# Norming each slot's finished rows inside the expert loop of a decoder layer

## The diff under test

Every list entry now carries its token number, plus 4096 where the token comes up again in a later expert. The token number alone (`routed.tokens`) still steers gathers and scatter-adds; the marked number (`routed.finals`) is out of bounds for rows that are not finished, and a transfer bounded by SEQ - 1 skips these. In each step of the expert loop GpSimd, after the landing of a slot's scatter-add, fetches that slot's finished rows from x2; one step later ScalarE squares them, GpSimd makes the root, VectorE scales, and GpSimd scatters the result to the output. The pass over 16 row tiles, the tables `late_rows` and `row_owner` and the zeroing of the former are gone. For the last two slots the rows are fetched into free weight buffers, summed, normed and scattered; the second-last slot's results are scatter-added to x2 before the last slot's rows are fetched. The cut diff:

```diff
-            sp.wait_ge(owner_set, 1)
-            sp.dma_start(owner.rearrange("(p t) w -> p (t w)", p=P), own[:]).then_inc(rows_set, 16)
-            for rows in (h3, x2, late):
+            for rows in (h3, x2):
...
-                    sp.dma_start(late[bass.ds(row, P), :], zeros[:]).then_inc(rows_set, 16)
...
+                for c in range(2):
+                    dve.tensor_scalar(again[:, c:c + 1], ids[:, c:c + 1], ids[:, 1 - c:2 - c], float(AGAIN), ALU.is_lt, ALU.mult)
...
-            def load_row(t):
-                sp.dma_start(final_row(t), x2[t * P:(t + 1) * P, :]).then_inc(row_in[t], 16)
-            blocks = Blocks(sp, plan)
-            wait_apart(sp, sp_passed, (y_free[0], last * 1))
-            wait_apart(sp, sp_passed, (y_free[1], blocks.before))
-            for t in range(BUFFERS):
-                wait_apart(sp, sp_passed, (lo_done, split(ahead, t)))
-                load_row(t)
-            wait_apart(sp, sp_passed, (gu_used, last * GU + GU))
-            for t in range(BUFFERS, TILES):
-                load_row(t)
-            for t in range(TILES):
-                sp.wait_ge(scaled, t + 1)
-                sp.dma_start(out[0, t * P:(t + 1) * P, :], final_row(t)).then_inc(row_out, 16)
...
+            def add_slot(slot, after, between=None):
                 add(slot, 0, slot + 1)
                 with pool.If(after.had_b == 1):
                     add(slot, 1, after.before)
-                    added(0, slot + 1)
+                if between is not None:
+                    between()
+                added(0, slot + 1)
+                with pool.If(after.had_b == 1):
                     added(1, after.before)
-                with pool.Else():
-                    added(0, slot + 1)
+            def root_final(slot, after):
+                n = snap(pool, slot + 1)
+                wait_apart(pool, pool_passed, (final_squared[0], n))
+                with pool.If(after.had_b == 1):
+                    wait_apart(pool, pool_passed, (final_squared[1], after.before))
+                pool.tensor_scalar(final_root[:], final_ss[:], 1.0 / D, EPS, ALU.mult, ALU.add).then_inc(final_mean, 1)
+                wait_apart(pool, pool_passed, (final_mean, n))
+                pool.tensor_tensor(final_root[:], final_root[:], half[:], ALU.pow).then_inc(final_rooted, 1)
+            def store_final(slot, after):
+                def store(b, count, scaled):
+                    pool.tensor_copy(to_index[b][:], routed.finals[0:(P, NARROW)[b], bass.ds(slot * 2 + b, 1)]).then_inc(to_ready[b], 1)
+                    wait_apart(pool, pool_passed, (to_ready[b], snap(pool, count)), (final_scaled[b], snap(pool, scaled)))
+                    pool.indirect_dma_start(out=out.rearrange("a s d -> (a s) d"),
+                                            out_offset=bass.IndirectOffsetOnAxis(ap=to_index[b][:, :1], axis=0),
+                                            in_=final_to[b][:], in_offset=None, bounds_check=SEQ - 1, oob_is_err=False
+                                            ).then_inc(final_stored[b], 16)
+                if not is_first(slot):
+                    wait_apart(pool, pool_passed, (final_stored[0], snap(pool, slot * 16)))
+                store(0, slot + 1, slot + 1)
+                with pool.If(after.had_b == 1):
+                    store(1, after.before, after.before)
+            def free_final(after):
+                with pool.If(after.had_b == 1):
+                    wait_apart(pool, pool_passed, (final_stored[1], snap(pool, after.before * 16)))
+                    pool.sem_inc(final_free, 1)
+            def fetch(to, index, done):
+                pool.indirect_dma_start(out=to, out_offset=None, in_=x2[:, :],
+                                        in_offset=bass.IndirectOffsetOnAxis(ap=index[:, :1], axis=0),
+                                        bounds_check=SEQ - 1, oob_is_err=False).then_inc(done, 16)
+            def fetch_final(slot, after, between=None):
+                def take(b, count):
+                    pool.tensor_copy(from_index[b][:], routed.finals[0:(P, NARROW)[b], bass.ds(slot * 2 + b, 1)]).then_inc(from_ready[b], 1)
+                    wait_apart(pool, pool_passed, (from_ready[b], snap(pool, count)))
+                    fetch(final_from[b][:], from_index[b], final_in[b])
+                take(0, slot + 1)
+                if between is not None:
+                    between()
+                with pool.If(after.had_b == 1):
+                    wait_apart(pool, pool_passed, (final_free, after.before))
+                    take(1, after.before)
+            def settle(i):
+                done = earlier(pool, i, 2)
+                after = gone(pool, done)
+                if isinstance(i, int) and i < FIRST_FINAL:
+                    add_slot(done, after)
+                    fetch_final(done, after)
+                else:
+                    normed = earlier(pool, i, FIRST_FINAL)
+                    behind_it = gone(pool, normed)
+                    add_slot(done, after, lambda: root_final(normed, behind_it))
+                    store_final(normed, behind_it)
+                    fetch_final(done, after, lambda: free_final(behind_it))
+                return done, after
...
-            def keep_late(b, count):
-                wait_apart(pool, pool_passed, (y_kept[b], snap(pool, count + 1)))
-                pool.indirect_dma_start(out=late[:, :], out_offset=bass.IndirectOffsetOnAxis(ap=fix_index[b][:, :1], axis=0),
-                                        in_=y_sb[b][:], in_offset=None).then_inc(late_out[b], 16)
...
             for k in range(2 * FIXED):
                 index_fix(k, (second_last, last)[k // 2])
+            third_last, after_third = settle(last)
             pool.wait_ge(fix_ready, 2 * FIXED)
-            for b in range(2):
-                pool.indirect_dma_start(out=owner[:, :], out_offset=bass.IndirectOffsetOnAxis(ap=fix_index[2 + b][:, :1], axis=0),
-                                        in_=nobody[0:(P, NARROW)[b]], in_offset=None, bounds_check=SEQ - 1, oob_is_err=False).then_inc(disowned, 16)
-            wait_apart(pool, pool_passed, (lo_done, last * UNITS + UNITS))
-            for k in range(2 * FIXED):
-                gather_rows(fix_row(k), x2, k, fix_in[k])
-            pool.wait_ge(disowned, 32)
-            for b in range(2):
-                gather_rows(fix_out_index[b][:], owner, b, own_in[b])
-            roots(0, 2)
-            keep_late(0, last)
-            with pool.If(after.had_b == 1):
-                keep_late(1, after.before)
-            with pool.Else():
-                pool.sem_inc(late_out[1], 16)
-            roots(2, 6)
-            for b in range(2):
-                pool.wait_ge(late_out[b], 16)
-                pool.sem_inc(late_kept, 1)
-            wait_apart(pool, pool_passed, (x_ps[0], last + 1))
-            wait_apart(pool, pool_passed, (x_ps[1], until.here))
-            for b in range(2):
-                gather_rows(tokens[b][:], late, 2 + b, late_in[b])
-            roots(6, 10)
-            fix_roots(0)
-            roots(10, 13)
-            roots(13, 16)
-            fix_roots(1)
-            for b in range(2):
-                pool.wait_ge(own_in[b], 16)
-            pool.wait_ge(row_out, 16 * TILES)
-            for k in range(2 * FIXED):
-                scatter_fix(k)
+            wait_apart(pool, pool_passed, (lo_done, split(second_last, fix_units - 1)))
+            for k in range(2):
+                fetch(fix_row(k), fix_index[k], fix_in[k])
+            root_final(third_last, after_third)
+            store_final(third_last, after_third)
+            for k in range(2):
+                pool.wait_ge(fix_in[k], 16)
+            add_slot(second_last, after)
+            for k in range(2, 2 * FIXED):
+                fetch(fix_row(k), fix_index[k], fix_in[k])
+            for slot in range(FIXED):
+                fix_roots(slot)
+                for k in range(2 * slot, 2 * slot + 2):
+                    scatter_fix(k)
+            wait_apart(pool, pool_passed, (final_stored[0], second_last * 16))
+            free_final(after_third)
...
+            def square_final(slot, after):
+                n = snap(act, slot + 1)
+                act.wait_ge(final_in[0], snap(act, n * 16))
+                if not is_first(slot):
+                    act.wait_ge(final_stored[0], snap(act, slot * 16))
+                act.activation(final_to[0][:], final_from[0][:], ACT.Square, accum_out=final_ss[:, 0:1]).then_inc(final_squared[0], 1)
+                with act.If(after.had_b == 1):
+                    act.wait_ge(final_in[1], snap(act, after.before * 16))
+                    act.wait_ge(final_squared[0], n)
+                    act.activation(final_to[0][high_part], final_from[1], ACT.Square,
+                                   accum_out=final_ss[high_part, 1:2]).then_inc(final_squared[1], 1)
+            def normed(i):
+                slot = earlier(act, i, FIRST_FINAL)
```

(134 more changed lines are left out.)

105 lines of the change are left out of this document (52 added, 53 removed).

## What the kernel has to compute

```python
x = x + hybrid_mixer(rmsnorm(x, g_mix), ...)
x = x + memory_cross_attention(rmsnorm(x, g_xattn), rmsnorm(mem, g_mem), ...)
x = x + hierarchical_moe(rmsnorm(x, g_ffn), w_grp, b_grp, w_rt, b_rt, w_gate, w_up, w_down)
return rmsnorm(x, g_final)

def rmsnorm(x, g):
    return x * rsqrt(mean(x * x, axis=-1) + 1e-6) * g

# in hierarchical_moe, for each expert e on the tokens that chose it:
y = (silu(xb @ w_gate[e]) * (xb @ w_up[e])) @ w_down[e]
out[token] += gate * y          # two experts of one group per token
```

## The kernel as it stood

| what | value |
|---|---|
| median of three runs | 2067.85 us (2067.18 to 2068.96) |
| the profiled execution | 2066.86 us, its span 2065.1 us |
| TensorE matmul busy | 1939.9 us, 94% |
| VectorE busy | 1210.6 us, 59% |
| ScalarE busy | 946.7 us, 46% |
| GpSimd busy | 406.8 us, 20% |
| HBM read, written | 346.28 MB, 66.36 MB |

### One profiled run, no edit

One profiled execution on the slowest core, in us unless ns is written; L12 is line 12 of the kernel. 1 busy time (PEld: TensorE's weight loads), 2 busy tenths in 40 slices (PEclk: granted clock), 3 DMA queues, 4 the chain that ended last, 5 costly groups with the idle time before them and its releaser, 6 DMA issues. The chain is left out here.

```text
span 2065.1 us, 33035 instructions
## 1 busy us (share of the span) xinstructions
PE 1939.9 (94%) x9737; PEld 1614.6 (78%) x9738; DVE 1210.6 (59%) x1585; ACT 946.7 (46%) x1289; POOL 406.8 (20%) x500
## 2 busy tenths in 40 slices
PE   7999999999999998999999938999999999999990
PEld 6788888888888897888888736888888888888870
DVE  4643543543453562444444456788968687886855
ACT  4421331231331453233333225678867686776753
POOL 1220220220211001011111121123212131232323
PEclk9999999999999999999999968999999999999995
DMA  4524323322432542222222248899999899998967
GB/s 158 184 66 139 113 62 134 116 76 105 141 95 89 173 133 100 102 102 102 102 102 102 92 155 326 292 341 373 379 336 347 299 352 340 337 369 306 342 221 297
DMA packets 187073, 412.94 MB, mean 200 GB/s; under 512 B 16568, under 2 KB 95968, under 8 KB 186996
## 3 DMA queue, kind: packets, MB, share of 16 engines
q1 hardware_dynamic: 172420, 365.65, 48.8%
q0 software_dynamic: 13888, 44.70, 8.3%
q10 hardware_dynamic: 688, 1.57, 0.2%
HBM read 346.28 MB, written 66.36 MB: 200 GB/s over the span
## 5 line engine op out<-in xcount | busy, mean ns | idle before, releaser
L2483 DVE TENSOR_TENSOR gu_lo<-gu_raw,gu_hi 128x1024 fp32r<-128x1024 f32 x264 | 307.3, 1218 | 12.5 <-ACT gu_hi L2333 8.8
L2333 ACT ACTIVATE gu_hi<-gu_raw 128x1024 fp32r<-128x1024 f32 x264 | 264.3, 1053 | 18.6 <-PE moe_ps L112 14.2
L428 ACT ACTIVATE w_hi<-w_raw 128x1024 fp32r<-128x1024 f32 x82 | 86.9, 1060 | 313.4 <-PE mix_ps L112 228.8
L110 PE MATMUL moe_ps<-gu_hi,moe_xT_hi_A 128*128 128x512 f32 x552 | 221.2, 401 | 2.8 <-DVE moe_xT_lo_A L2510 2.6
L112 PE MATMUL moe_ps<-gu_hi,moe_xT_lo_A 128*128 128x512 f32 x552 | 217.2, 393 | 0.0
L111 PE MATMUL moe_ps<-gu_lo,moe_xT_hi_A 128*128 128x512 f32 x552 | 217.1, 393 | 0.0
L532 DVE TENSOR_TENSOR w_lo<-w_raw,w_hi 128x1024 fp32r<-128x1024 f32 x82 | 100.9, 1233 | 178.7 <-ACT w_hi L428 178.7
L110 PE MATMUL mix_ps<-hT_hi,w_hi 128*128 128x512 f32 x512 | 200.6, 392 | 1.2 <-issue 1.2
L111 PE MATMUL mix_ps<-hT_lo,w_hi 128*128 128x512 f32 x512 | 199.3, 389 | 0.0
L112 PE MATMUL mix_ps<-hT_hi,w_lo 128*128 128x512 f32 x512 | 199.2, 389 | 0.0
L2483 DVE TENSOR_TENSOR down_lo<-down_raw,down_hi 128x1024 fp32r<-128x1024 f32 x132 | 152.7, 1217 | 36.0 <-ACT down_hi L2333 36.0
(11 more groups left out here) (380 smaller groups left out, 4340.0 us busy)
## 6 DMA issues: line engine op xcount, KB each, us to landing
gu_raw<-in_w_gate_dram SPq DMA_DIRECT2D x136, 512.0 KB, 7.8
gu_raw<-in_w_up_dram SPq DMA_DIRECT2D x136, 512.0 KB, 8.5
down_raw<-in_w_down_dram SPq DMA_DIRECT2D x136, 512.0 KB, 7.7
w_raw<-in_w_in_dram SPq DMA_DIRECT2D x78, 512.0 KB, 3.9
late_rows<-zero_rows SPq DMA_DIRECT2D x17, 512.0 KB, 3.8
xres<-in_x_dram SPq DMA_DIRECT2D x16, 512.0 KB, 3.5
x<-xres SPq DMA_DIRECT2D x16, 512.0 KB, 2.6
xa<-x SPq DMA_DIRECT2D x16, 512.0 KB, 4.3
```

Source lines behind the costliest of these rows:

```text
L110: pe.matmul(out, ahi, bhi, start=first, stop=False)
L428: act.activation(out, w_raw[:, u % 2], ACT.Copy).then_inc(hi_done, 1)
L2333: act.activation(hi_unit(u), raw_unit(b), ACT.Copy).then_inc(hi_done, 1)
L2483: dve.tensor_tensor(lo_unit(u), raw_unit(b), f32(hi_unit(u)), ALU.subtract).then_inc(lo_done, 1)
```

## Timing with the edit

Run time went up by 3.6%.

The changed kernel takes 2144.8 us (median of 4 runs, 2137.0 to 2150.67) against 2068.37 us (4 runs) for the kernel before: 1.0363 times as long, 95% interval 1.0346 to 1.038. The profiled execution has a span of 2148.7 us, against 2065.1.

The account below looks back on a forecast made before the run. The prediction took TensorE to set the expert loop's time, with a serial tail of some 50 us behind it. Minus 17 (tail), minus 1 (attention), plus 6 (loop) made 12 us less: 2056 us, range 2043 to 2073.

Parts of the forecast that it names:

- The tail loses 17 us: Behind the last matmul: sixteen row tiles' loads, squares, scales and stores go, a serial rest stays; end near 2048, 17 us earlier.
- The attention stage gives back 1 us: In the attention stage: dropping the zeroing of late rows gives about 1 us.
- The loop costs 6 us: In the expert loop: GpSimd's serial round, near 17 us of an 18.5 us slot, makes gathers late and stalls transposes; 6 us charged.
- VectorE and ScalarE have room: In the expert loop: a square (1.1 us) and a scale (1.3 us) more per slot fit on these engines.
- The rival of weights late on full DMA queues: In the expert loop: late weights cost 1 us in 31 slots or 3 us behind 11 narrow blocks; about 2078 us; slower 0.21.
- The strongest way to the other side: Late gathers or late weights cost 1 us in 31 slots or 3 us behind 11 narrow blocks; about 2078 us; slower 0.21.

## Review

### Why the prediction was wrong

I forecast 2056 us, 12 less than before; the kernel took 2144.8, and 76 more than before. The main cause is GpSimd's in-order queue: scatter-add, its landing, index copy, store, index copy, fetch and gather follow each other there, and one such round often takes longer than a short slot of matmuls. The expert stretch, from the first gate product to the last matmul, took 771.2 us before and 872.7 in the changed kernel. With only GpSimd's part of the norm in the loop, and no squares or scales, it took 885.6 us (the kernel 2161.83); with every fetch and store emptied of its rows 888.4 (2150.7); with none of the norm in the loop 770.3 (2040.16).

- **The tail loses 17 us: right, with some luck in the pieces.** It had 49.7 us behind the last matmul and has 32.7. I put the scatter-add's landing at 2024, or 8.6 us behind the last matmul, and GpSimd went on 8.5 us behind it; but the scatter-add started later than I had it, 2.8 us behind the last matmul, and took 4.7 us to land, not 9.2. Behind it, sums of 1.3 us for 2.4, squares of 2.5 for 1.3 and a root of 1.0 for 2.5 made up for each other. With the norm left out of the loop altogether the kernel took 2040.16 us, 0.9869 times the kernel before, with a tail of 26.0 us, so that gain is more than the tail with the norm in the loop gives.
- **The attention stage gives back 1 us: right.** The first gate product starts 0.9 us earlier in the two profiled executions.
- **The loop costs 6 us: this term failed.** It cost 101.5. I had named the mechanism, late gathers behind a GpSimd round of "near 17 us" in a slot of 18.5, and behind a narrow block 26, but took the 1.5 us for room. There was none. The shortest slots of the kernel before took 17.7 us, not 18.5, and the round is longer than I had it. Four times in a round an index copy of 0.18 us or more is followed by some 0.9 us before the DMA that uses it is issued, and issues stretch, one to 6.18 us. Two rounds in a row, with no narrow block, took 24.55 and 16.5 us where two slots of TensorE's take about 36. Over the stretch the gathers of tokens, one a round, came 25.6 us apart instead of 22.2.
- **The path of the damage: only half seen.** I priced late gathers alone. TensorE waited for these 13.0 us; it waited 50.0 us in 12 places for `hidden_A` (the product of gate and up halves that its down products need), since ScalarE stood for the late fetch (64.2 us) and VectorE for the late root (68.4 us) at the head of their steps. In the expert loop TensorE's waits come to 82.5 us, against 16.0 in the kernel before, so 66.5 of the 101.5 are pauses. The rest is slower matmuls: in the stretch the same 3568 of them kept TensorE busy 792.9 us instead of 757.7. Its granted clock, a share of full speed, was 0.90 to 0.98 in the stretches of 100 us from 1350 to 2050, where it had been 1.00 from 1350 to 1950. That the pauses brought it down was not isolated. In the kernel with only GpSimd's part the same damage came by the gathers alone: TensorE waited 90.1 us for them.
- **"VectorE and ScalarE have room": wrong for VectorE.** I read it from averages of 74 to 85% over 100 us. In a slot with only a block A, VectorE's own work is 17.15 us with the scale, and TensorE's shortest slots take 17.7. Squares and scales alone, with no GpSimd part, brought the stretch to 803.2 us; with the squares but not the scales it was 776.0. It does not simply add to GpSimd's part, which alone already makes 885.6.
- **The rival of weights late on full DMA queues was no cause.** With every row out of bounds, so that 16.8 MB less moved, the kernel took 2150.7 us, no less than with them.
- **The strongest way to the other side** named the right cause, late gathers, but at 1 us a slot; and its sum was off: minus 17, minus 1 and plus 31 to 33 make 2081 to 2083 us, not 2078. The loss was near 3.3 us a slot (101.5 over 31), and it deserved more than a fifth of the chances, as the round I had counted left 1.5 us.

That the order within the queue matters is shown by a kernel with the complete computation in which only the store's issue goes ahead of the wait for the scatter-add's landing: 2107.69 us, 37 less than the changed kernel and still 1.0199 times the kernel before. Which part of the round costs most, the landing waited for, the gaps behind index copies or the stretched issues, was not taken apart further.

### What to carry to other kernels

Before work is put on an engine with a low share, write its round for the shortest step: all waits for landings, index copies and gaps, in the order of its queue, and compare it with the step. A landing waited for in the middle of a queue is paid by everything behind it, so put independent issues ahead of it, as far as what they need is ready by then. And for an engine at 75 to 85% on average look at the shortest step, not at the mean: there it was all but full, and 1.28 us of added work in a slot cost the stretch some 27 us.

### What the runs showed of the hardware

- **GpSimd's small instructions run long where VectorE works without a gap beside them.** In the kernel with only GpSimd's part of the norm in the loop, the issue of a scatter-add that has a median near 1.5 us took 8.91 (GpSimd, then VectorE, start us and us):

```profile
1603.12 8.91 POOL L2045 DMA_INDIRECT x<-y_sb_B,out_index_B  x1 [0.91 <-POOL out_index_B L2043]
```

```profile
1602.66 8.02 DVE L2519 TENSOR_TENSOR gu_lo<-gu_raw,gu_hi 128x1024 fp32r<-128x1024 f32 x7
1610.60 0.67 DVE L2525 TENSOR_TENSOR hidden_A<-silu_A,moe_ps 128x512 f32<-128x512 f32 x1
```

  It ended 1.35 us after the last of seven instructions that read two SBUF tensors. The 6.18 us store of the changed kernel (1492.32 to 1498.50) lies likewise over VectorE's five splits from 1491.79 to 1497.54. The Trainium skill's page SBUF — State Buffer, section Who interferes with whom, says that a VectorE instruction with two SBUF inputs contends with a GpSimd instruction that reads SBUF. These places agree with that, and they show the wait reaching over a whole run of such instructions. The same section infers that a tensor_tensor does not hold up the making of descriptors for a DMA; these two DMA issues did run long beside tensor_tensor instructions, 8.91 and 6.18 us against medians near 1.5 and 1.1. The kernel before has it too: in its expert loop four GpSimd instructions took 4.7 to 5.6 us, three of them index copies, each over such a run of splits. No run here took VectorE's work away to test it, so it stays a reading of the traces.
- **A transfer with nothing to move still takes its time.** With all rows out of bounds the fetch in the loop landed 6.0 us after its issue (median), against 7.0 with its rows. Near the end of that kernel, after the weight loads, the four emptied fetches of the last two slots landed in 2.1 us (median), while the DMA engines were busy 0.02 to 0.04 of their time instead of the expert stretch's 0.85. So most of the 6.0 us was neither the rows' bytes nor the least time of such a transfer. The traffic beside it is the likely reason; no run isolated it.
